# Stick-breaking queries, keys and values by token rows of 512 columns over three PSUM banks, with the scores of two head pairs in one item

## The chip, the cores and the metric

The kernel runs on one NeuronCore of a Trainium2 chip (trn2). The metric is the device time of one execution in microseconds (us). One execution is also recorded by the hardware profiler; all rows shown here come from that one. The engines are PE (TensorE, matmuls; PEld are its weight loads), DVE (VectorE), ACT (ScalarE), POOL (GpSimd) and SP (SyncE, which issues the loads). Each engine works through its own list of instructions in order and waits on semaphores.

## The reference

Two transformer blocks of two layers each, 256 tokens, 1024 features. The change touches only the hybrid mixer of the first block, which runs twice (layers 0 and 1). What it computes there, cut to what matters (y_a, left out, is the gated delta rule on the dn_ columns):

```python
def hybrid_mixer(h, w_in, conv_w, a_log, dt_bias, dn_out_norm, sb_q_norm, sb_k_norm, w_branch_a, w_branch_b, w_out):
    dn_qkv, dn_z, dn_b, dn_a, sb_q, sb_k, sb_v, gate_a, gate_b = split_cols(h @ w_in)
    ...
    qb = rmsnorm(to_heads(sb_q, 8, 128), sb_q_norm)      # per head of 128
    kb = rmsnorm(to_heads(sb_k, 8, 128), sb_k_norm)
    vb = to_heads(sb_v, 8, 128)
    o_b = stick_breaking_attention(qb, kb, vb)
    y_b = o_b @ w_branch_b
    return (sigmoid(gate_a) * y_a + sigmoid(gate_b) * y_b) @ w_out

def stick_breaking_attention(q, k, v):    # s < t
    z = q @ k.T * scale
    log_1mb = -softplus(z)                # masked
    survive = reverse_cumsum(log_1mb) - log_1mb
    return exp(log_sigmoid(z) + survive) @ v
```

## The kernel before

Every product is an f32 product made of three fp32r matmuls: weight and activation are each split into a high and a low part, and PE adds hi·hi, hi·lo and lo·hi in PSUM (lines 421 to 423). The weights stream in as **items** of 2048 columns per partition, 1 MB each. An item passes through a ring of three slots: SP loads `raw`, ACT makes `w_hi` (`split_hi`, line 402), DVE makes `w_lo` (`split_lo`, line 408), PE multiplies. On ACT, `split_hi` of item j+3 is the last thing of item j, since it waits until PE has used item j; on DVE, `split_lo` of item j+2 stands in item j (from item 27 on that of item j+3).

The list MIX1 gives the 42 items of the first block's mixer. Items 0 to 14 are z, beta/alpha and the k, q, v of the delta rule. Then, before the change: items 15 and 16 are `sbq`, `sbk` (queries and keys of two heads, 256 columns), 17 and 18 the same for the next two heads, 19 and 20 `svr` (512 columns of the values, first and second half of the 1024 features), 21 to 24 again `sbq`, `sbk`, `sbq`, `sbk`, 25 and 26 `svr`; 27 to 30 are `gb` (gate b), 31 to 34 `b` (branch b), 35 and 36 `z`, 37 to 40 `ga`, 41 `a`. An `sbq` or `sbk` item is made by `tokens`: for each of the two token tiles 8·3 matmuls of 256 columns into one half of a bank. Items of 512 columns are made by `by_weight_rows`: for each token tile 4·3 matmuls of 512 columns into a bank of its own; two such items (h = 0 and h = 1) fill the pair of banks, and `s_pair` tells when the first token tile of the pair is complete, `s_used` when the item is.

The code for each engine is one loop over the items, written by hand: what an engine does around item j is chosen by comparisons with j. That list, with the semaphores, is the whole order; no scheduler moves anything. The parts of the stick stage, for a head pair r of 0 to 3:

- norm of q or k: ACT squares the bank (line 2084), DVE sums (2366), ACT takes the root (2086), DVE inverts and scales into `sb_tok` (2375), PE turns it by four transposes into bank 5 (`turn_sb_pe`, 1856), DVE copies it out with its gain (`sb_ready_dve`, 2383). Bank 5 is one, so a turn waits for the copy of the turn before (`s_sbr`).
- scores on PE at the end of item `SBK[r] + 2`; absolute value, exponential and logarithm on ACT at `+ 3` (`stick_logs_act`, 2152 to 2156); softplus on DVE at `+ 3` (2390); cumulative sums on PE at `+ 4`; exponential on ACT at `+ 5` (2161); product with the values on PE at `+ 5`; `ob_hi` on ACT (2167) and `ob_lo` on DVE (2397) at `+ 6`.

From item 28 on (LEVEL0) PE also does step j-28 of the delta rule at the end of item j. Step 2 writes into banks 6 and 7, which the scores of pairs 0 and 2 also use, so it waits until `ob_lo` of pair 2 is out (`s_oblo`, 6). The sigmoid of gate b stands on ACT at the end of item 30 (line 2104).

## Time and profile before

| | us |
|---|---|
| median of three runs | 2599.41 (2598.93 to 2600.7) |
| the profiled execution | 2599.58 |
| its span, first to last instruction | 2597.7 |
| PE busy | 2586.5 |
| DVE busy | 2028.6 |
| ACT busy | 1544.6 |
| POOL busy | 121.4 |

The time outside the span is 1.9 us. PE's granted clock is 1.000 of full speed (2.4 GHz) over the span. In a timeline row the first number is the start in us from the start of the span, the second the duration. The duration of a matmul overlaps with the next ones; how fast PE gets through them is read from the difference of the starts. The stick stage of layer 0 lies between 280 and 420 us. In layer 1 the same rows stand 693.1 us later (the square of item 21 starts at 336.86 and at 1029.98).

### The profile page before, as it was taken

To read this page: it belongs to the slowest core of one execution; us is meant where nothing else is said; L and a number is where in the kernel's file an instruction comes from. 1 tells how busy PE (TensorE), PEld (TensorE's weight loads), DVE (VectorE), ACT (ScalarE), POOL (GpSimd) and SP (SyncE) were. 2 spreads that over 40 slices of the span, in tenths; PEclk is the share of its full clock that TensorE was granted. 3 is DMA by queue.
4 is the path that set the end of the run, shared out by engine and by line. 5 is a ranking of instruction groups with operands and counts; after the bars stand their busy time and mean duration, and the time that the engine had idled before them with its cause. 6 is when DMAs were issued, how large, how long until landed. Compare 5 with 4: busy or idle time off the path is not lost.

```text
span 2597.7 us, 34900 instructions
## 1 busy us (share of the span) xinstructions
PE 2586.5 (100%) x14184; PEld 2211.3 (85%) x14184; DVE 2028.6 (78%) x2078; ACT 1544.6 (59%) x1703; POOL 121.4 (5%) x148
## 2 busy tenths in 40 slices
PE   9999999999999999999999999999999999999999
PEld 7889998888888899888888889978888889988887
DVE  8887754698799686557998995676997996677987
ACT  6556774465565567645656555555656555655654
POOL 0000170000000004400000000000000000000000
PEclk9999999999999999999999999999999999999999
DMA  8646444466465555545747465544755646544662
GB/s 260 227 152 214 155 155 170 145 227 225 150 230 173 171 164 166 178 143 178 237 164 233 161 204 181 161 146 154 243 195 188 209 162 189 161 146 148 215 229 105
DMA packets 354876, 475.03 MB, mean 183 GB/s; under 512 B 28758, under 2 KB 279966, under 8 KB 354462
## 3 DMA queue, kind: packets, MB, share of 16 engines
q1 hardware_dynamic: 349246, 469.86, 55.1%
q8 instruction: 113, 1.85, 0.3%
q10 hardware_dynamic: 4416, 1.90, 0.3%
q0 software_dynamic: 1056, 1.05, 0.3%
q14 instruction: 45, 0.37, 0.0%
HBM read 467.13 MB, written 5.64 MB: 182 GB/s over the span
## 4 chain that ended last, share of the span: by engine, by line
PE 97%; ACT 1%; DVE 1%; DMA 0%; SPq 0%; issue 0%; DVEq 0%; ACTq 0%
PE bank L421 29%; PE bank L423 29%; PE bank L422 29%; PE bank L1020 1%; PE bank L565 1%; PE bank L1909 1%; PE bank L1885 1%; DMA raw<-in_ffn_w_in 0%; PE bank L2790 0%; PE bank L2737 0%; PE bank L2726 0%; ACT w_hi L402 0%; PE bank L1833 0%; PE bank L1832 0%; PE bank L1856 0%; PE bank L2747 0%
## 5 line engine op out<-in xcount | busy, mean ns | idle before, releaser
L421 PE MATMUL bank<-w_hi,xn_hi 128*128 128x512 f32 (+2 forms) x1856 | 704.4, 380 | 1.4 <-DVE xn_lo L537 0.8
L423 PE MATMUL bank<-w_hi,xn_lo 128*128 128x512 f32 (+2 forms) x1856 | 691.9, 373 | 0.0
L422 PE MATMUL bank<-w_lo,xn_hi 128*128 128x512 f32 (+2 forms) x1856 | 691.0, 372 | 0.0
L408 DVE TENSOR_TENSOR w_lo<-raw,w_hi 128x2048 fp32r<-128x2048 f32 (+2 forms) x190 | 411.6, 2168 | 217.3 <-ACT w_hi L402 216.7
L1157 ACT ACTIVATE w_hi<-raw 128x2048 fp32r<-128x2048 f32 x192 | 367.3, 1913 | 135.6 <-DMA raw<-in_ffn_w_out 39.7
L402 ACT ACTIVATE w_hi<-raw 128x2048 fp32r<-128x2048 f32 (+2 forms) x198 | 358.0, 1809 | 147.8 <-PE bank L423 146.6
L1265 DVE TENSOR_TENSOR w_lo<-raw,w_hi 128x2048 fp32r<-128x2048 f32 x192 | 438.4, 2284 | 1.0 <-ACT w_hi L1157 0.9
L421 PEld LDWEIGHTS bank<-w_hi,xn_hi 128*128 128x128 f32 x1856 | 349.7, 188 | 64.5 <-issue 5.2
L423 PEld LDWEIGHTS bank<-w_hi,xn_lo 128*128 128x128 f32 x1856 | 349.5, 188 | 61.3
L422 PEld LDWEIGHTS bank<-w_lo,xn_hi 128*128 128x128 f32 x1856 | 350.0, 189 | 56.4
L421 PE MATMUL bank<-w_hi,hid_hi 128*128 128x512 f32 x704 | 278.1, 395 | 0.0
L423 PE MATMUL bank<-w_hi,hid_lo 128*128 128x512 f32 x704 | 274.7, 390 | 0.0
L422 PE MATMUL bank<-w_lo,hid_hi 128*128 128x512 f32 x704 | 274.2, 389 | 0.0
L421 PE MATMUL bank<-xn_hi,w_hi 128*128 128x256 f32 (+1 forms) x736 | 212.0, 288 | 0.0
L423 PE MATMUL bank<-xn_hi,w_lo 128*128 128x256 f32 (+1 forms) x736 | 208.1, 283 | 0.0
L422 PE MATMUL bank<-xn_lo,w_hi 128*128 128x256 f32 (+1 forms) x736 | 208.1, 283 | 0.0
L423 PEld LDWEIGHTS bank<-w_hi,hid_lo 128*128 128x128 f32 x704 | 132.1, 188 | 27.9
L421 PEld LDWEIGHTS bank<-w_hi,hid_hi 128*128 128x128 f32 x704 | 132.2, 188 | 26.6 <-DVE hid_lo L1284 0.5
L422 PEld LDWEIGHTS bank<-w_lo,hid_hi 128*128 128x128 f32 x704 | 132.4, 188 | 26.2
L423 PE MATMUL bank<-w_hi,x_mixed_lo 128*128 128x512 f32 x384 | 149.4, 389 | 0.0
L421 PE MATMUL bank<-w_hi,x_mixed_hi 128*128 128x512 f32 x384 | 149.4, 389 | 0.0
L422 PE MATMUL bank<-w_lo,x_mixed_hi 128*128 128x512 f32 x384 | 149.4, 389 | 0.0
(404 smaller groups left out, 3922.8 us busy)
## 6 DMA issues: line engine op xcount, KB each, us to landing
raw<-in_w_in SPq DMA_DIRECT2D x122, 1024.0 KB, 5.2
raw<-in_ffn_w_in SPq DMA_DIRECT2D x126, 512.0 KB, 5.4
raw<-in_ffn_w_out SPq DMA_DIRECT2D x44, 1024.0 KB, 5.2
raw<-in_ffn_w_down SPq DMA_DIRECT2D x44, 1024.0 KB, 5.2
raw<-in_ffn_w_gate SPq DMA_DIRECT2D x64, 512.0 KB, 4.3
raw<-in_ffn_w_up SPq DMA_DIRECT2D x64, 512.0 KB, 5.3
block<-in_ffn_w_in SPq DMA_DIRECT2D x48, 512.0 KB, 7.6
block<-in_ffn_w_gate SPq DMA_DIRECT2D x24, 512.0 KB, 6.6
```

The source lines that it names most:

```text
L402: act.activation(in_order(kind, slot, w_hi), as_loaded(kind, slot), ACT.Copy).then_inc(s_hi, 1)
L408: dve.tensor_tensor(in_order(kind, slot, w_lo), as_loaded(kind, slot), in_order(kind, slot, w_hi).bitcast(F32), ALU.subtract).then_inc(s_l ...
L421: pe.matmul(out, a_hi, b_hi, start=start, stop=False, skip_group_check=check)
L422: pe.matmul(out, a_hi, b_lo, start=False, stop=False, skip_group_check=check)
L423: return pe.matmul(out, a_lo, b_hi, start=False, stop=stop, skip_group_check=check)
L565: mm = pe.transpose(b4[2 * t + n][:, k, :], src[:, P * k:P * k + P], ident)
L1020: mm = pe.transpose(bank[6 + par][:, 256 * kk + P * t:256 * kk + P * t + P], hidden[par][:, t, P * kk:P * kk + P], ident)
L1157: act.activation(w_hi[p.slots[j]][:, :], src[:, :], ACT.Copy).then_inc(s_hi, 1)
L1265: dve.tensor_tensor(w_lo[p.slots[j]][:, :], src[:, :], w_hi[p.slots[j]][:, :].bitcast(F32), ALU.subtract).then_inc(s_lo, 1)
L1885: mm = pe.matmul(b[:, out], C[m], src, start=False, stop=True, skip_group_check=True)
L1909: mm = pe.matmul(b4[banks[h // 4]][:, h % 4, :], lhs(h), rhs(h), start=start, stop=stop)
```

## The change

1. The queries and keys come like the values: items 15 to 26 are now six pairs of 512 columns, `svr`, `sbq`, `sbk` (heads 0 to 3), `sbq`, `sbk`, `svr` (heads 4 to 7). All go through `by_weight_rows`; `tokens` is gone. The values are no longer collected in bank 2 by a doubled product; both token tiles have a bank.
2. The pairs rotate over banks 0, 1 and 2 (`PAIR_BANKS`). A pair waits for the last reader of each bank. The first one, item 15, starts in bank 0, which item 14 has used.
3. A norm now covers four heads of one token tile instead of two heads of both tiles: two norms in each of the items 18, 20, 22 and 24. The turn of the first tile stands between the halves of the next item, that of the second tile at its end. `sb_ready_dve` of the first tile stands at the end of DVE's next item, behind `split_lo`.
4. Scores: pairs 0 and 1 both in item 22, pairs 2 and 3 both in item 27 (`STICK`), each part of the stick stage at its distance from there: logarithms and softplus in 23 and 28, sums in 24 and 29, values in 25 and 30, `ob_hi` and `ob_lo` in 26 and 31.
5. `z` comes ahead of `b`: items 31, 32 and 33 to 36.

```diff
@@ -90,10 +90,11 @@
 
 MIX1 = ([("zr", 0), ("zr", 1), ("ba", 4096)] + [("k", 1024 + 256 * i) for i in range(4)] + [("q", 256 * i) for i in range(4)]
         + [("v", 2048 + 256 * i) for i in range(4)]
-        + [("sbq", 4112), ("sbk", 5136), ("sbq", 4368), ("sbk", 5392), ("svr", (6160, 0)), ("svr", (6160, 1)),
-           ("sbq", 4624), ("sbk", 5648), ("sbq", 4880), ("sbk", 5904), ("svr", (6672, 0)), ("svr", (6672, 1))]
-        + [("gb", (8208 + 512 * n, h)) for n in range(2) for h in range(2)] + [("b", (512 * n, h)) for n in range(2) for h in range(2)]
-        + [("z", (3584, h)) for h in range(2)] + [("ga", (7184 + 512 * n, h)) for n in range(2) for h in range(2)] + [("a", (0, 0))])
+        + [(kind, (at + 512 * n, h)) for kind, at, n in (("svr", 6160, 0), ("sbq", 4112, 0), ("sbk", 5136, 0),
+                                                         ("sbq", 4112, 1), ("sbk", 5136, 1), ("svr", 6160, 1)) for h in range(2)]
+        + [("gb", (8208 + 512 * n, h)) for n in range(2) for h in range(2)] + [("z", (3584, h)) for h in range(2)]
+        + [("b", (512 * n, h)) for n in range(2) for h in range(2)] + [("ga", (7184 + 512 * n, h)) for n in range(2) for h in range(2)]
+        + [("a", (0, 0))])
 
 OUT1 = [("a", (0, 1)), ("a", (512, 0)), ("a", (512, 1))] + [("out", 0), ("out", 2)] + [("out_half", i) for i in range(4, 8)]
 
...
@@ -1587,16 +1575,17 @@
         KINDS1 = [k for k, _ in MIX1]
         BY_DVE, BY_CONV = ("sbq", "sbk", "b"), ("k", "q", "v")
         READ_DVE = sum(k in BY_DVE for k in KINDS1[:-1])
-        UNREAD1 = [MIX1.index(("svr", (at, 0))) for at in (6160, 6672)]
-        READ_ACT = N1 - 1 - READ_DVE - 12 - len(UNREAD1)
-        BY_PAIRS = ("gb", "b", "z", "ga")
+        READ_ACT = N1 - 1 - READ_DVE - 12
+        BY_PAIRS = ("svr", "sbq", "sbk", "gb", "b", "z", "ga")
         PAIRS = [j for j in range(N1) if KINDS1[j] in BY_PAIRS and MIX1[j][1][1] == 1]
         PAIR0 = PAIRS[0] - 1
-        BANK_USERS = [j for j in range(PAIR0) if j - 1 not in UNREAD1]
+        PAIR_BANKS = ((0, 1), (0, 1), (2, 0), (1, 2), (0, 1), (2, 0)) + ((1, 0),) * (len(PAIRS) - 6)
+        SB = [j for j in PAIRS if KINDS1[j] in ("sbq", "sbk")]
+        STICK = (22, 22, 27, 27)
         K0, BA0, Q0, V0 = (KINDS1.index(k) for k in ("k", "ba", "q", "v"))
         GB0, B0, GA0 = (KINDS1.index(k) for k in ("gb", "b", "ga"))
-        SBQ, SBK, Z = ([j for j, k in enumerate(KINDS1) if k == kind] for kind in ("sbq", "sbk", "z"))
-        SBV = [j + 1 for j in UNREAD1 for _ in range(2)]
+        Z = [j for j, k in enumerate(KINDS1) if k == "z"]
+        SBV = [j for j in PAIRS if KINDS1[j] == "svr" for _ in range(2)]
         FIRST_COLUMNS = slice(3072, 3584)
 
         SPREAD0, PRODUCT0, VTURN0 = 13, 14, 14
...
+
+            return PAIR_BANKS[PAIRS.index(j if j in PAIRS else j + 1)]
 
         def wait_pair_bank(pe, l, j, t):
-            if j > PAIR0:
-                wait_read(pe, l, j - 2 + t)
+
+            b = pair_banks(j)[t]
+            for i in range(PAIRS.index(j + 1) - 1, -1, -1):
+                if b in PAIR_BANKS[i]:
+                    wait_read(pe, l, PAIRS[i] - 1 + PAIR_BANKS[i].index(b))
+                    return
+            if b < 2:
+                wait_read(pe, l, max(i for i in range(PAIR0) if bank1(i) == b))
             else:
-                former = max(i for i in BANK_USERS if bank1(i) == t)
-                wait_read(pe, l, former + (former in UNREAD1))
+                pe.wait_ge(s_egb, l * 2 + 2)
+                pe.wait_ge(s_dm, l * 4 + 4)
...
-                if j in BANK_USERS:
-                    wait_read(pe, l, BANK_USERS[BANK_USERS.index(j) - 2])
-                if j == UNREAD1[0]:
-                    pe.wait_ge(s_egb, l * 2 + 2)
-                    pe.wait_ge(s_dm, l * 4 + 4)
+                if j < PAIR0:
+                    wait_read(pe, l, j - 2)
                 if j == B0:
...
                 elif kind in BY_PAIRS:
                     h = MIX1[j][1][1]
                     for t in range(NT):
                         if h == 0:
                             wait_pair_bank(pe, l, j, t)
-                        mm = by_weight_rows(pe, slot, bank[t][:, :], h, t, *((ob_hi, ob_lo) if kind == "b" else (xn_hi, xn_lo)))
+                        mm = by_weight_rows(pe, slot, bank[pair_banks(j)[t]][:, :], h, t,
+                                            *((ob_hi, ob_lo) if kind == "b" else (xn_hi, xn_lo)))
                         if h == 1 and t == 0:
                             mm.then_inc(s_pair, 1)
+                        if j - 1 in SB and t == 0:
+                            turn_sb_pe(pe, l, 2 * SB.index(j - 1))
...
                 for r in range(4):
-                    if j == SBK[r] + 5:
+                    if j == STICK[r] + 3:
                         stick_out_pe(pe, l, r)
-                    if j == SBK[r] + 4:
+                    if j == STICK[r] + 2:
                         stick_sums_pe(pe, l, r)
-                    if j == SBK[r] + 2:
+                    if j == STICK[r]:
                         stick_scores_pe(pe, l, r)
-                    if j == SBQ[r] + 1:
-                        turn_sb_pe(pe, l, 2 * r)
-                    if j == SBK[r] + 1:
-                        turn_sb_pe(pe, l, 2 * r + 1)
+                if j - 1 in SB:
+                    turn_sb_pe(pe, l, 2 * SB.index(j - 1) + 1)
                 if j >= LEVEL0:
...
         def stick_scores_pe(pe, l, r):
-            pe.wait_ge(s_sbr, l * 8 + (2 * r + 2))
+            pe.wait_ge(s_sbr, l * 8 + 4 * (r // 2) + 4)
...
+            def sb_norms(j, t):
+                n = 2 * SB.index(j) + t
+                act.activation(sb_sq[:, :, :], b4[pair_banks(j)[t]], ACT.Square).then_inc(s_sbsq, 1)
+                act.wait_ge(s_sbss, l * 8 + (n + 1))
+                if n:
+                    act.wait_ge(s_readv, l * READ_DVE + n)
+                act.activation(sb_root[:, :], sb_ss[:, :], ACT.Sqrt, bias=eps_col[:, 1:2]).then_inc(s_sbroot, 1)
...
-                    if j == SBK[r] + 6:
+                    if j == STICK[r] + 4:
                         stick_out_act(act, l, r)
-                    if j == SBK[r] + 5:
+                    if j == STICK[r] + 3:
                         stick_weights_act(act, l, r)
-                    if j == SBK[r] + 3:
+                    if j == STICK[r] + 1:
...
                 if kind in BY_PAIRS:
                     if arg[1]:
-                        if kind != "b":
-                            wait_first_tokens(act, l, j)
-                            take_pair(kind, arg[0], 0)
-                        act.wait_ge(s_used, pm.base + (j + 1 + START))
-                        if kind != "b":
-                            take_pair(kind, arg[0], 1)
+                        for t in range(NT):
+                            if t:
+                                act.wait_ge(s_used, pm.base + (j + 1 + START))
+                            elif kind != "b":
+                                wait_first_tokens(act, l, j)
+                            if j in SB:
+                                sb_norms(j, t)
+                            elif kind != "b":
+                                take_pair(j, kind, arg[0], t)
                     b = None
                 else:
...
-                    if j == SBK[r] + 6:
+                    if j == STICK[r] + 4:
                         stick_out_dve(dve, l, r)
-                    if j == SBQ[r] + 2:
-                        sb_ready_dve(dve, l, 2 * r)
-                    if j == SBK[r] + 2:
-                        sb_ready_dve(dve, l, 2 * r + 1)
+                if j - 2 in SB:
+                    sb_ready_dve(dve, l, 2 * SB.index(j - 2) + 1)
                 for r in range(4):
-                    if j == SBK[r] + 3:
+                    if j == STICK[r] + 1:
                         stick_softplus_dve(dve, l, r)
...
-                if kind in ("sbq", "sbk"):
-                    sb_scale_dve(dve, l, j, n)
+                if j in SB:
+                    sb_scale_dve(dve, l, j, 0)
+                    sb_sums_dve(dve, l, 2 * SB.index(j) + 1)
+                    sb_scale_dve(dve, l, j, 1)
+                if j - 1 in SB:
+                    sb_ready_dve(dve, l, 2 * SB.index(j - 1))
...
         def sb_ready_dve(dve, l, n):
-            r, is_k = n // 2, n % 2
-            dst = (sq_, sk_)[is_k][:, 2 * r:2 * r + 2, :]
+            g, is_k, t = n // 4, n // 2 % 2, n % 2
+            dst = (sq_, sk_)[is_k][:, 4 * g:4 * g + 4, tok(t)]
             col = (V_SBQ, V_SBK)[is_k]
             dve.wait_ge(s_sbt, l * 8 + (n + 1))
-            dve.tensor_scalar(dst, pair[5], vecs[0][:, l, col:col + 1], float(P) ** 0.5 if is_k else 1.0, ALU.mult,
+            dve.tensor_scalar(dst, b4[5], vecs[0][:, l, col:col + 1], float(P) ** 0.5 if is_k else 1.0, ALU.mult,
                               ALU.mult).then_inc(s_sbr, 1)
```

What stands on the engines at the three places of which the prediction speaks (waits in brackets; `w_hi` is `split_hi`, `w_lo` is `split_lo`).

DVE around the first softplus, before: from the scaling of item 18's norm to the sum in item 21.

```order
L2375 TENSOR_TENSOR sb_tokens_122<-bank,sb_rnorm 128x512 [waits sb_turned]
L2383 TENSOR_SCALAR sb_qT<-bank,vecs_51 128x512 [waits sb_turned]
L2390 SCALAR_TENSOR_TENSOR stick_143<-bank,stick_143 128x384 [waits stick_logs]
L2390 SCALAR_TENSOR_TENSOR stick_143<-bank,stick_143 128x384
L408 TENSOR_TENSOR w_lo_69<-raw_63,w_hi_66 128x2048 [waits item_hi]
L2383 TENSOR_SCALAR sb_kT<-bank,vecs_51 128x512 [waits sb_turned]
L408 TENSOR_TENSOR w_lo_70<-raw_64,w_hi_67 128x2048 [waits item_hi]
L2390 SCALAR_TENSOR_TENSOR stick_144<-bank,stick_144 128x384 [waits stick_logs]
L2390 SCALAR_TENSOR_TENSOR stick_144<-bank,stick_144 128x384
L2366 TENSOR_REDUCE sb_sums<-sb_squares 128x4 [waits sb_squares]
```

The same on DVE now, from the second norm of item 22 to the end of item 23.

```order
L2355 TENSOR_REDUCE sb_sums<-sb_squares 128x4 [waits sb_squares]
L2361 RECIPROCAL sb_rnorm<-sb_root 128x4 [waits sb_root]
L2365 TENSOR_TENSOR sb_tokens_122<-bank,sb_rnorm 128x512 [waits sb_turned]
L2380 SCALAR_TENSOR_TENSOR stick_143<-bank,stick_143 128x384 [waits stick_logs]
L2380 SCALAR_TENSOR_TENSOR stick_143<-bank,stick_143 128x384
L2380 SCALAR_TENSOR_TENSOR stick_144<-bank,stick_144 128x384 [waits stick_logs]
L2380 SCALAR_TENSOR_TENSOR stick_144<-bank,stick_144 128x384
L409 TENSOR_TENSOR w_lo_70<-raw_64,w_hi_67 128x2048 [waits item_hi]
L2373 TENSOR_SCALAR sb_qT<-bank,vecs_51 128x4x128 [waits sb_turned] x2
```

Two softplus of pair 0 and two of pair 1 now stand together, ahead of `w_lo` of item 25 and the copies of the turned queries.

ACT around the first logarithms, before: `w_hi` of item 21 (end of item 18), then item 19 and the start of item 20.

```order
L402 ACTIVATE w_hi_66<-raw_63 128x2048 [waits item_used,slot0_loaded]
L2152 ACTIVATE stick_143<-bank 128x384 [waits stick_scores] x2
L2154 ACT_TABLE_LOAD
L2154 ACTIVATE stick_143<-stick_143 128x768
L2156 ACT_TABLE_LOAD
L2156 ACTIVATE stick_143<-stick_143,eps_col 128x768
L402 ACTIVATE w_hi_67<-raw_64 128x2048 [waits item_used,slot1_loaded]
L2089 ACTIVATE sb_v<-bank 128x512 [waits item_used]
```

ACT now: `w_hi` of item 25 (end of item 22), then item 23.

```order
L403 ACTIVATE w_hi_67<-raw_64 128x2048 [waits item_used,slot1_loaded]
L2140 ACTIVATE stick_143<-bank 128x384 [waits stick_scores] x2
L2142 ACT_TABLE_LOAD
L2142 ACTIVATE stick_143<-stick_143 128x768
L2144 ACT_TABLE_LOAD
L2144 ACTIVATE stick_143<-stick_143,eps_col 128x768
L2140 ACTIVATE stick_144<-bank 128x384 [waits stick_scores] x2
L2142 ACT_TABLE_LOAD
L2142 ACTIVATE stick_144<-stick_144 128x768
L2144 ACT_TABLE_LOAD
L2144 ACTIVATE stick_144<-stick_144,eps_col 128x768
L403 ACTIVATE w_hi_68<-raw_65 128x2048 [waits item_used,slot2_loaded]
```

The chain of pair 1 now stands directly behind that of pair 0, and `w_hi` of item 26 and the next norm behind both.

ACT around the sigmoid of gate b, before: item 30 and the copies of the delta step in item 31. The first row is `ob_hi` of pair 3; that of pair 2 stands two items earlier, in item 28.

```order
L2167 ACTIVATE ob_hi<-bank 128x256 [waits stick_out] x2
L2029 ACTIVATE gate_b<-bank 128x512 [waits pair_first_tokens]
L2029 ACTIVATE gate_b<-bank 128x512 [waits item_used]
L402 ACTIVATE w_hi_66<-raw_63 128x2048 [waits item_used,slot0_loaded]
L2104 ACT_TABLE_LOAD
L2104 ACTIVATE gate_b<-gate_b 128x2048
L2188 ACTIVATE dn_qT<-bank 64x8x64 [waits delta_pe]
L2188 ACTIVATE dn_qT<-bank 64x8x64
```

ACT now: from the weights of pairs 2 and 3 in item 30 to the delta step's copies in item 31.

```order
L2149 ACT_TABLE_LOAD
L2149 ACTIVATE stick_143<-bank 128x384 [waits stick_sums] x2
L2149 ACTIVATE stick_144<-bank 128x384 [waits stick_sums] x2
L2017 ACTIVATE gate_b<-bank 128x512 [waits pair_first_tokens]
L2017 ACTIVATE gate_b<-bank 128x512 [waits item_used]
L403 ACTIVATE w_hi_66<-raw_63 128x2048 [waits item_used,slot0_loaded]
L2092 ACT_TABLE_LOAD
L2092 ACTIVATE gate_b<-gate_b 128x2048
L2155 ACTIVATE ob_hi<-bank 128x256 [waits stick_out] x4
L2176 ACTIVATE dn_qT<-bank 64x8x64 [waits delta_pe]
L2176 ACTIVATE dn_qT<-bank 64x8x64
```

`ob_hi` of pairs 2 and 3 now stands behind the sigmoid.

## Rows read from the trace of the kernel before

**Rows 1.** The page, busy us of each engine; below it span and granted clock.
```profile
PE 2586.5 (100%) x14184; PEld 2211.3 (85%) x14184; DVE 2028.6 (78%) x2078; ACT 1544.6 (59%) x1703; POOL 121.4 (5%) x148
...
core 0: 2597.7 us, clock 1.000
```
**Rows 2.** Timeline of PE, item 15: start us, us, what, [idle before].
```profile
281.86 0.36 PE L421 MATMUL bank<-w_hi,xn_hi 128*128 128x256 f32 x1
282.06 0.28 PE L422 MATMUL bank<-w_lo,xn_hi 128*128 128x256 f32 x1
282.18 0.28 PE L423 MATMUL bank<-w_hi,xn_lo 128*128 128x256 f32 x1
...
287.69 1.02 PE L1816 MATMUL bank<-log_rows,consts 128*128 128x512 f32 x2
```
**Rows 3.** Timeline of PE, item 19 of 512 columns, a turn, item 20.
```profile
318.04 0.40 PE L423 MATMUL bank<-w_hi,xn_lo 128*128 128x512 f32 x1
318.27 0.39 PE L421 MATMUL bank<-w_hi,xn_hi 128*128 128x512 f32 x1
...
321.68 0.60 PE L1856 MATMUL bank<-consts,sb_tokens 128*128 128x128 f32 x4
322.04 0.47 PE L421 MATMUL bank<-w_hi,xn_hi 128*128 128x512 f32 x1
...
327.61 1.92 PE L1885 MATMUL bank<-stick,consts 128*128 128x256 f32 x12
```
**Rows 4.** Timeline of PE: scores of one pair, then the next item.
```profile
329.29 0.36 PE L1872 MATMUL bank<-stick_mask_r,ident_r 128*128 128x256 f32 x1
...
330.83 0.36 PE L421 MATMUL bank<-w_hi,xn_hi 128*128 128x256 f32 x1
```
**Rows 5.** Timeline of DVE: the convolution of item 14.
```profile
279.93 2.76 DVE L2293 SCALAR_TENSOR_TENSOR conv_acc<-bank,vecs,conv_acc 128x255 f32<-128x255 f32 x6 [0.61 <-ACT conv_acc L2075]
```
**Rows 6.** Timeline of ACT: a norm, then split_hi.
```profile
343.92 0.60 ACT L2084 ACTIVATE sb_squares<-bank 128x512 f32<-128x512 f32 x1 [2.51 <-PE bank L423]
...
345.48 1.90 ACT L402 ACTIVATE w_hi<-raw 128x2048 fp32r<-128x2048 f32 x1
```
**Rows 7.** Timeline of DVE: the same norm with split_lo in between.
```profile
344.55 0.69 DVE L2366 TENSOR_REDUCE sb_sums<-sb_squares 128x4 f32<-128x512 f32 x1 [2.31 <-ACT sb_squares L2084]
345.15 2.28 DVE L408 TENSOR_TENSOR w_lo<-raw,w_hi 128x2048 fp32r<-128x2048 f32 x1
...
347.60 0.69 DVE L2375 TENSOR_TENSOR sb_tokens<-bank,sb_rnorm 128x512 f32<-128x512 f32 x1
348.21 0.74 DVE L2383 TENSOR_SCALAR sb_qT<-bank,vecs 128x512 f32<-128x512 f32 x1
```
**Rows 8.** Timeline of ACT: the logarithms of one pair, then split_hi.
```profile
318.32 0.84 ACT L2152 ACTIVATE stick<-bank 128x384 f32<-128x384 f32 x2
319.22 1.28 ACT L2154 ACT_TABLE_LOAD   x1
...
323.56 1.90 ACT L402 ACTIVATE w_hi<-raw 128x2048 fp32r<-128x2048 f32 x1
```
**Rows 9.** Timeline of DVE: the softplus behind them.
```profile
323.68 1.02 DVE L2390 SCALAR_TENSOR_TENSOR stick<-bank,stick 128x384 f32<-128x384 f32 x2 [4.25 <-ACT stick L2156]
```
**Rows 10.** Timeline of PE: delta step 0 behind item 28, values of one pair and delta step 1 behind item 29.
```profile
390.02 1.20 PE L1916 MATMUL bank<-inv,l_t 32*32 32x32 f32 x64
...
396.74 0.59 PE L1894 MATMUL bank<-stick,sb_v 128*128 128x256 f32 x2
...
398.14 0.21 PE L1925 MATMUL bank<-dn_qT,inv_t 32*32 32x32 f32 x1
```
**Rows 11.** Timeline of ACT: ob_hi of a pair; the end of item 30.
```profile
398.93 0.66 ACT L2167 ACTIVATE ob_hi<-bank 128x256 fp32r<-128x256 f32 x2
...
405.05 0.60 ACT L2029 ACTIVATE gate_b<-bank 128x512 f32<-128x512 f32 x1 [2.12 <-PE bank L423]
...
408.81 1.92 ACT L2104 ACTIVATE gate_b<-gate_b 128x2048 f32<-128x2048 f32 x1
```

More of the change, by code:

```diff
@@ L1482, in build @@
         sb_sq = put("sb_squares", [4, P], at=shared + 51200)
-        sb_tok = [put(f"sb_tokens{r}", [NT, 256], at=shared + 49152 + 4096 * r) for r in range(2)]
+        sb_tok = [put(f"sb_tokens{r}", [4, P], at=shared + 49152 + 4096 * r) for r in range(2)]
         Mi = put("l_t", [NT, HEADS, P], at=shared + 57344)
@@ L1661, in parts @@
                     return [(slot_view(slot, 4, 512), rows(a[w][l])[:, 4 * h:4 * h + 4, column:column + 512])]
-                if kind == "svr":
-                    column, h = at
-                    return [(slot_view(slot, 4, 512), rows(a["w_in"][l])[:, 4 * h:4 * h + 4, column:column + 512])]
                 if kind == "out":
@@ L1853, in turn_sb_pe @@
                 pe.wait_ge(s_la, l * 4 + 2)
-            for h in range(2):
-                for t in range(NT):
-                    mm = pe.transpose(b4[5][:, 2 * h + t, :], sb_tok[n % 2][:, t, P * h:P * h + P], ident)
+            for h in range(4):
+                mm = pe.transpose(b4[5][:, h, :], sb_tok[n % 2][:, h, :], ident)
             mm.then_inc(s_sbt, 1)
```

49 lines of the change are left out of this document (13 added, 36 removed).

## The prediction

> **What bounds the kernel now.** The page comes first: PE is busy 2586.5 of 2597.7 us [rows 1]. The other engines have hundreds of us to spare in total, but PE has 11 us, so PE's list is the time: what the change takes out of it is gained, and every wait of PE that it makes is lost, unless it is covered. I then read PE's timeline in the stick stage, and there the duration column misleads. A matmul of 256 columns has 0.28 us and one of 512 has 0.39, but the starts are 0.12 and 0.23 us apart [rows 2, 3]; only the starts tell the price. There is no gap in that stage. Then the timelines of ACT and DVE in the same stage, for one question: how long is the chain between two PE instructions that depend on each other, and how much PE work lies between them. Before, a new part of the chain stands at each item, and PE never waits.
>
> **Part 1, the matmuls.** A queries or keys item goes from 48 matmuls of 256 columns to 24 of 512. By the starts, 48 times 0.12 is 5.76 us [rows 2]; 24 times 0.227 (0.23 rounded in the rows) is 5.45 [rows 3]. Whole items give the lower bound: 5.83 us for item 15, 5.57 for item 20, each with its restart [rows 2, 3]. So 0.26 to 0.31 us each; 8 items a layer, two layers: 4.2 to 5.0 us, and I take 5.0. The durations would have given 48 times 0.28 less 24 times 0.39, 4.1 us an item and 65 us in all; that is the trap. The count of transposes, scores, sums, norms, DMAs and splits stays. Four turns of a layer move to the middle of an item; a turn with its restart takes 0.36 us there [rows 3], and as many clusters at ends of items disappear, so I put this at nothing, plus or minus 0.5 a layer. SP's list is the same; its loads wait for `split_lo` of three items back, and 1 MB lands while PE does an item. z ahead of b moves two table loads of ACT to a place where ACT waits anyway; nothing.
>
> **Part 2, item 15.** It now starts in bank 0, which item 14 has just filled, where it used to take the bank of item 13. PE is ready at 281.86 [rows 2]; DVE's convolution of item 14 ends at 279.93 + 2.76 = 282.69 [rows 5]. Wait: 0.9 us a layer, with 0.1 for the semaphore.
>
> **Part 3, the second norm of items 18 and 20.** Let E be the end of item 18 on PE. The first tile is done 2.7 us before E, its square at E - 1.9 [rows 6]. DVE does its sums (0.6), `split_lo` of item 20 (2.2), the inverse and scaling (0.9) [rows 7], to E + 1.8; then the second tile's sums to E + 2.4, root 0.3, and ACT is free for `split_hi` of item 21 at E + 2.8, done at E + 4.7 [rows 6]. DVE's `split_lo` of item 21 waits for that and ends at E + 6.9, and `sb_ready` of the first tile stands behind it: E + 7.7 [rows 7]. PE, after 5.5 us of item 19 and 0.5 of the first turn, wants to make the second turn at E + 6.0. Queued behind it is all of PE. Wait 1.6 us, and the same at items 20 and 21: 3.2 a layer.
>
> **Part 4, item 23, the large one.** With E the end of item 22: the norm chain as above frees ACT at E + 4.6 (scores take 1.5 us a pair [rows 4] and are long there). Then come both logarithm chains, 5.2 us each from the first absolute value to the next `split_hi` [rows 8], four table loads of 1.28 included: E + 15.1. Softplus of pair 1 on DVE 1.0 [rows 9], `split_lo` of item 25 2.2, `sb_ready` 0.7 [rows 7]: E + 19.1. PE does 3.1 us of scores and 6.0 of item 23 with its middle turn, and stands at E + 9.1 before the second turn. Wait: 10.0 us a layer. Before, a single chain of 5.2 us lay on ACT, and the copy that PE's turn waited for stood ahead of it or behind one softplus only. After this stop PE is behind ACT and DVE, and I find no wait in items 24 to 28.
>
> The Trainium skill (ScalarE: Activation LUTs, What ACT_TABLE_LOAD costs) gives a switch of tables as about 1.28 us and a drain of about 1.38 on top. [Rows 8] show 1.28 and the exponential starting 1.30 us after the load's start, so the trace doesn't bear out the drain. By the page four loads would add 5.5 us a layer to this wait; the sum goes by the rows.
>
> **Part 5, item 29.** From the end E of item 27 PE has the scores of pairs 2 and 3 (3.1), item 28 (5.5) and delta step 0 (1.2 [rows 10]), to E + 9.8; its next matmul needs bank 1, read by ACT as gate b. ACT has from E + 0.2 `split_hi` (1.9), the chain of pair 2 without its first load (4.0), that of pair 3 (5.2), and then the read of 0.6 [rows 8, 11]: E + 12.0 with the semaphore. Wait 2.2 us.
>
> **Part 6, delta step 2 behind item 30.** It waits for `ob_lo` of pair 2, which used to be out two items before. ACT, after the end E of item 30: read 0.5, `split_hi` 1.9, table load 1.3, sigmoid 1.9, `ob_hi` of two heads 0.7 [rows 8, 11], and DVE 0.4 for the last `ob_lo` (the nearest row is a DVE operation of 512 columns at 0.69 [rows 7]; this one has 256): with 0.2 to start, E + 6.9. PE covers it with the values of two pairs, 1.4 us each [rows 10]: E + 2.8. Wait about 4.1 us. Queued behind it are the rest of step 2 and item 31; DVE's later delta steps wait for these, and their distance to PE stays what it was.
>
> **The sum.** Waits a layer: 0.9 + 3.2 + 10.0 + 2.2 + 4.1 = 20.4 us, 40.8 in both, since layer 1 runs the same list with the same distances. Less 5.0: +35.8. On the profiled execution's 2599.6 us that is 2635.4; the median of the runs, 2599.4, differs by 0.2. I say 2636. Since PE has no slack elsewhere, nothing gives this back.
>
> **The rivals.**
> - Only PE's list counts (faster). If every new wait were covered, the 4.2 to 5.0 us would stay: 2595. The point that decides is the turn at the end of item 23: its copy would have to be out 9.1 us after item 22, which is true only if DVE reached `sb_ready` without the softplus of pair 1. The order of the changed kernel puts it behind. For it speaks only that the trace of before has no wait of PE here to measure one by. The durations' 65 us (2535) hang on the same condition and on reading the wrong column.
> - The waits are half as long. Each of them is a difference of two long chains. If ACT is 2 to 3 us earlier everywhere than I have it (the norm's roots ahead of the logarithms are the softest part), items 19, 21 and 29 don't wait, item 23 waits 7 and step 2 waits 3: 11 us a layer, with item 15, less the gain: 2617.
> - PE's clock falls. Its granted clock is 1.000 over the span [rows 1], and no gap in this stage is there to show what a pause does. If it dropped to 1.2 GHz, half speed, after the 10 us stop, each half item run so would take 2.7 us more (twelve starts of 0.227 us doubled [rows 3]). Half an item after item 23 in both layers gives +5.4, 2641; a whole item there and half a one behind step 2 gives +16, 2652. The Trainium skill (TensorE: Matmul & The Clock Gate, Why this matters for your kernels) says that gaps of PE between matmul bursts bring the clock back to half; that is this rival. By that rule 2641 is the time; no run so far shows it.
> - The change doesn't do what it says. The list of the changed kernel has 384 matmuls fewer, 16 times 24, so part 1 is there.
>
> **How the numbers follow.** Forecast at full clock 2636: 0.50. The clock falls, about 2641: 0.32. Half waits, 2617: 0.12. All covered, 2595: 0.06. The range reaches from the half case to the longer form of the clock case, 2614 to 2652, which leaves out the last case and the tails. Faster by over 0.2% (5.2 us, about what a measurement of this kernel can tell from no change): 0.04, since the covered case sits at that edge. Within: 0.03. Slower: 0.93.
>
> **What would show it.** In the trace of the changed kernel: starts of the queries' matmuls 0.23 us apart (part 1). PE idle of 0.9 us ahead of item 15, released by the convolution; 1.6 us ahead of the turns that end items 19 and 21; some 10 us ahead of the turn that ends item 23, released by DVE's copy of the turned queries; 2 us at item 29, released by ACT's read of gate b; 4 us ahead of delta step 2, released by `ob_lo`. PE's busy time should fall or stay and its idle time rise from 11 to about 52 us. A granted clock below 1.000 and matmul starts 0.43 to 0.45 us apart behind the stops would show the clock case. I am wrong if the wait of item 23 is under 7 us, since half of the sum hangs on it, or if PE still has no gap in this stage.

## The result and the profile after

The changed kernel takes 2649.73 us (median of 4 runs, 2648.57 to 2649.79), the kernel before 2599.63 on the same chip: ratio 1.0191, 95% interval 1.0176 to 1.0206. It is 50.1 us slower; 36.4 were forecast. The first rows are the page's busy times and the span with the granted clock, to be read against [rows 1].

```profile
PE 2595.6 (98%) x13800; PEld 2200.5 (83%) x13800; DVE 2031.7 (77%) x2078; ACT 1526.7 (58%) x1689; POOL 107.2 (4%) x148
...
core 0: 2647.9 us, clock 0.992
```

PE's idle time is span less busy: 52.3 us, where it was 11.2. So 41.1 of the 50.2 us in the span are new waits. The other 9.1 are busy time, though PE has 384 matmuls fewer, and the clock is no longer 1.000. The list of PE's waits has, in its own columns, the total, the number of times and the longest:

```profile
PE bank L1844 <- DVE sb_qT L2373: 23.2, 4, 10.1
PE bank L1922 <- DVE ob_lo L2387: 8.6, 2, 4.3
PE bank L422 <- ACT gate_b L2017: 4.2, 2, 2.1
PE bank L1844 <- DVE sb_kT L2373: 3.8, 2, 1.9
PE bank L422 <- DVE conv_acc L2282: 1.5, 2, 0.7
```

None of these five stood in the list of before. In the timeline of layer 0 they are, in order: item 15, the turns that end items 19, 21 and 23, item 29, and delta step 2 behind item 30.

```profile
282.62 0.47 PE L422 MATMUL bank<-w_hi,xn_hi 128*128 128x512 f32 x1 [0.74 <-DVE conv_acc L2282]
...
320.73 0.63 PE L1844 MATMUL bank<-consts,sb_tokens 128*128 128x128 f32 x4 [1.62 <-DVE sb_qT L2373]
...
334.71 0.63 PE L1844 MATMUL bank<-consts,sb_tokens 128*128 128x128 f32 x4 [1.93 <-DVE sb_kT L2373]
...
359.76 1.08 PE L1844 MATMUL bank<-consts,sb_tokens 128*128 128x128 f32 x4 [9.88 <-DVE sb_qT L2373]
...
402.83 0.47 PE L422 MATMUL bank<-w_hi,xn_hi 128*128 128x512 f32 x1 [2.11 <-ACT gate_b L2017]
...
425.78 1.51 PE L1922 MATMUL bank<-inv,l_t 64*64 64x64 f32 x12 [4.29 <-DVE ob_lo L2387]
```

They sum to 20.6 us; layer 1 has 0.74, 1.62, 1.92, 10.11, 2.11 and 4.29, 20.8. The chain behind the large one stands on ACT, timeline of item 23, and on DVE, the last three rows:

```profile
345.13 0.84 ACT L2140 ACTIVATE stick<-bank 128x384 f32<-128x384 f32 x2
346.03 1.28 ACT L2142 ACT_TABLE_LOAD   x1
347.32 0.85 ACT L2142 ACTIVATE stick<-stick 128x768 f32<-128x768 f32 x1
...
350.36 0.85 ACT L2140 ACTIVATE stick<-bank 128x384 f32<-128x384 f32 x2
...
355.59 1.89 ACT L403 ACTIVATE w_hi<-raw 128x2048 fp32r<-128x2048 f32 x1
...
355.71 1.02 DVE L2380 SCALAR_TENSOR_TENSOR stick<-bank,stick 128x384 f32<-128x384 f32 x2 [4.21 <-ACT stick L2144]
...
356.65 2.29 DVE L409 TENSOR_TENSOR w_lo<-raw,w_hi 128x2048 fp32r<-128x2048 f32 x1
358.87 0.74 DVE L2373 TENSOR_SCALAR sb_qT<-bank,vecs 128x512 f32<-128x512 f32 x1
```

Two chains of 5.23 us each follow one another (345.13, 350.36, 355.59), each with two table loads of 1.28 us like the one at 346.03, and the copy that PE waits for, at 358.87, stands behind the softplus of pair 1 (355.71) and a `split_lo`.

The busy time is explained by PE's timeline behind that wait:

```profile
361.49 0.63 PE L424 MATMUL bank<-w_hi,xn_lo 128*128 128x512 f32 x1
361.92 0.63 PE L422 MATMUL bank<-w_hi,xn_hi 128*128 128x512 f32 x1
...
363.56 0.39 PE L423 MATMUL bank<-w_lo,xn_hi 128*128 128x512 f32 x1
363.79 0.39 PE L424 MATMUL bank<-w_hi,xn_lo 128*128 128x512 f32 x1
```

The starts are 0.43 us apart up to 363.2, and 0.23 afterwards. The column of the granted clock (the number behind the five busy columns) has 0.50 there, 1.2 GHz. The first row is the wait, then what follows:

```profile
349.90:359.70 9.80, 0.00 (x0) 0.00 (x0) 4.92 (x6) 7.45 (x8) 8.23 (x12) 0.67 0.00 0
359.70:363.00 3.30, 3.24 (x10) 2.79 (x11) 0.75 (x1) 0.00 (x0) 2.59 (x6) 0.50 0.86 305
```

### The profile page after: what moved, and what is told of

The parts are those of the page before. It is cut to its first block, busy times and chain, and to the rows that moved or that the text cites. A ratio compares the mean times of both kernels' runs of the same rounds, so it can differ in the third digit from the quotient of the medians.

```text
span 2647.9 us, 34108 instructions
## 1 busy us (share of the span) xinstructions
PE 2595.6 (98%) x13800; PEld 2200.5 (83%) x13800; DVE 2031.7 (77%) x2078; ACT 1526.7 (58%) x1689; POOL 107.2 (4%) x148
## 4 chain that ended last, share of the span: by engine, by line
PE 93%; DVE 3%; ACT 2%; ACTq 1%; issue 1%; DVEq 0%
PE bank L422 28%; PE bank L424 28%; PE bank L423 28%; PE bank L1008 1%; DVE w_lo L409 1%; PE bank L553 1%; PE bank L1897 1%; ACT w_hi L403 1%; PE bank L1873 1%; ACTq L2141 0%; PE bank L2780 0%; PE bank L2727 0%; PE bank L2716 0%; DVE sb_sums L2355 0%; ACT L2142 0%
## 5 line engine op out<-in xcount | busy, mean ns | idle before, releaser
L422 PE MATMUL bank<-w_hi,xn_hi 128*128 128x512 f32 (+2 forms) x1728 | 685.3, 397 | 7.9 <-ACT gate_b L2017 4.2
L424 PE MATMUL bank<-w_hi,xn_lo 128*128 128x512 f32 (+2 forms) x1728 | 671.4, 389 | 0.0
L423 PE MATMUL bank<-w_lo,xn_hi 128*128 128x512 f32 (+2 forms) x1728 | 670.6, 388 | 0.0
L422 PEld LDWEIGHTS bank<-w_hi,xn_hi 128*128 128x128 f32 x1728 | 326.4, 189 | 76.8 <-issue 11.7
L424 PEld LDWEIGHTS bank<-w_hi,xn_lo 128*128 128x128 f32 x1728 | 325.9, 189 | 67.3
L423 PEld LDWEIGHTS bank<-w_lo,xn_hi 128*128 128x128 f32 x1728 | 326.7, 189 | 61.3
```

The costliest lines, as they stand in the source:

```text
L422: pe.matmul(out, a_hi, b_hi, start=start, stop=False, skip_group_check=check)
L423: pe.matmul(out, a_hi, b_lo, start=False, stop=False, skip_group_check=check)
L424: return pe.matmul(out, a_lo, b_hi, start=False, stop=stop, skip_group_check=check)
```

## The experiments

All runs are of edited versions of the changed kernel. Two theories stand against each other. **Waits and clock**: PE's list is the time, each wait is a difference of two chains that a move of one instruction shortens, and the half clock behind the long ones is the rest. **Work on ACT and DVE**: these engines are the bound of the stage, and a wait that is taken away at one item comes back at the next.

**1. The copy ahead of softplus and split_lo.** DVE's `sb_ready` of a pair's first tile moves from the end of its item to the start.

```diff
                 if j - 2 in SB:
                     sb_ready_dve(dve, l, 2 * SB.index(j - 2) + 1)
+                if j - 1 in SB:
+                    sb_ready_dve(dve, l, 2 * SB.index(j - 1))
...
-                if j - 1 in SB:
-                    sb_ready_dve(dve, l, 2 * SB.index(j - 1))
             return out1_dve(dve, pm, po, l)
```

> The changed kernel with one move on DVE: the copy of the first tile's turned queries or keys (sb_ready) stands at the start of DVE's items 19, 21, 23 and 25, ahead of softplus and split_lo, not at their end. Theory (order on DVE): the waits of 1.6, 1.9 and 10 us ahead of the second turns go, 27 us in both layers, and the slow clock behind them with it, some 6 us; the double chain of logarithms leaves about 1 us of wait at the sums of item 24; items 15 and 29 and delta step 2 keep theirs. 2619 us. Rival (the double chain of logarithms is too long wherever the copy stands): the wait of 10 us only moves to items 24 and 25, and no more than 10 us go: 2640.

Measured: 2625.02 us (2623.51 to 2626.11), ratio 1.0096 (1.0081 to 1.0111), nearer to the first theory, 6 us above its number. The three waits at the ends of items 19, 21 and 23, 13.4 us a layer, are gone; in their place stand two of 1.2, in the middle of item 25 and behind it, and the profile still has 10.4 us of clock where the theory took 6 off the 11.7 of the change: the stops of 2.11 us at item 29 are followed by half speed in both layers here. The first of the two new waits is for the scaled tokens:

```profile
359.95 0.66 PE L1844 MATMUL bank<-consts,sb_tokens 128*128 128x128 f32 x4 [1.23 <-DVE sb_tokens L2365]
```

**2. The scores apart again.** The scores of pairs 1 and 2 go back to an item of their own; columns and banks stay as in the change.

```diff
-        STICK = (22, 22, 27, 27)
+        STICK = (22, 23, 26, 27)
```

> The changed kernel with only part 4 taken back: the scores of the four head pairs in items 22, 23, 26 and 27, so that one chain of logarithms stands between two splits. Theory: the wait ahead of item 23's second turn falls from 10 to about 5.4 us (one chain and one softplus fewer, one pair of scores fewer on PE), the waits at item 29 and delta step 2 go with the slow clock behind the latter (6 us), the waits at items 15, 19 and 21 stay, and some 2 us a layer may come at item 25: about 2626 us. Rival (the new order of the norms, not the double scores, makes the large wait): the wait at item 23 stays near 10 us and the time is above 2635.

Measured: 2622.34 us (2619.37 to 2622.71), ratio 1.0087 (1.007 to 1.0104). The wait of item 23 falls from 9.9 to 4.75 us, by one chain of 5.2, and those at item 29 and at step 2 are gone altogether. The waits of items 15, 19 and 21 stay as they were (0.74, 1.62, 1.90), and the 2 us a layer that the theory allowed for at item 25 didn't come. So the joined scores cost half of the wait at item 23 and all of the two later ones. The profiled execution is the fastest of the four, 3 us under their median (clock 0.998, the others 0.996 to 0.997), so what its trace shows of the clock is less than usual.

**3. Both moves.**

> Both moves together: sb_ready first on DVE, scores in items 22, 23, 26 and 27. Theory: of the waits only the 0.7 us at item 15 is left for certain, and PE's list is shorter by about 3 us (16 items of 0.26 us less, against eight turns with a restart in the middle of an item): 2598 to 2604 us. Rival (waits move on to the next chain): 2610 or more, with waits of several us ahead of turns 25.

Measured: 2604.49 us (2603.99 to 2604.74, 10 runs), ratio 1.0018 (1.0008 to 1.0027). Together they take 45 of the 50 us; the theory's range ended at 2604. The trace has 1.94 us left in the middle of item 25 of layer 0, 1.93 in layer 1. The scaled tokens that PE waits for stand behind a `split_lo` (DVE's rows first, then PE's):

```profile
354.88 2.28 DVE L409 TENSOR_TENSOR w_lo<-raw,w_hi 128x2048 fp32r<-128x2048 f32 x1
...
357.32 0.69 DVE L2365 TENSOR_TENSOR sb_tokens<-bank,sb_rnorm 128x512 f32<-128x512 f32 x1
...
358.07 0.66 PE L1844 MATMUL bank<-consts,sb_tokens 128*128 128x128 f32 x4 [1.94 <-DVE sb_tokens L2365]
```

One more wait stands in the list of this run's waits, 1.20 us at line 1882, the values of pair 0, in layer 1 alone (at 1058.53). In layer 0 PE comes to the values later, since the clock has fallen behind the 1.94 us, and finds the weights ready.

**4. The clock by itself.** At the end of item 23 PE does 76 matmuls with zeros into a free bank; nothing reads them.

```diff
+                if j == 23:
+                    pe.wait_ge(s_readv, l * READ_DVE + 6)
+                    for i in range(76):
+                        pe.matmul(bank[2][:, 0:T], zeros[:, :], xn_hi[:, i % KC, :], start=True, stop=True)
                 if j - 1 in SB:
                     turn_sb_pe(pe, l, 2 * SB.index(j - 1) + 1)
```

> The changed kernel with 76 matmuls of zeros by 256 columns (about 9.1 us by the starts of 0.12 us) put on PE into the free bank 2 during the stop at the end of item 23; nothing that is computed changes. Clock theory: the stop of 10 us makes the clock fall to half for the next 3.5 to 4.7 us of work, at 1.8 and 2.4 us lost; with PE busy through most of the stop the matmuls of item 24 start 0.23 us apart at once, and the time falls by about 4 us to 2645.5. If the slow starts come from something else that the stop does (the burst of loads behind it, for instance), the time stays at 2649.7 or rises by what the filler overruns.

Measured: 2648.21 us (2647.13 to 2649.43). The edit works where it stands: 0.72 us of the wait is left in layer 0 and 0.94 in layer 1, and the clock behind it is 1.00 in this run's windows (rows 2 and 3, one for each layer):

```profile
350.00:360.00 10.00, 10.00 (x79) 9.72 (x79) 3.65 (x5) 9.00 (x9) 8.29 (x13) 1.00 0.00 0
360.00:363.00 3.00, 2.28 (x15) 1.91 (x14) 2.00 (x3) 0.00 (x0) 2.46 (x4) 1.00 0.39 88
...
1079.00:1083.00 4.00, 4.00 (x21) 3.34 (x21) 0.84 (x2) 0.70 (x2) 2.94 (x8) 1.00 0.81 262
...
334.00:340.00 6.00, 5.21 (x18) 4.25 (x19) 1.40 (x2) 1.08 (x2) 4.67 (x8) 0.72 0.56 179
1120.00:1126.00 6.00, 5.76 (x18) 4.62 (x19) 2.96 (x3) 3.56 (x5) 0.00 (x0) 0.72 0.01 3
```

But the windows of the last two rows have half-clock stretches that the first profile of the change didn't have at these places, behind pauses of 1.94 and 2.11 us. They give back most of what the filler won. By its median alone (1.5 us under the changed kernel, of 4 expected) the run shows nothing; only the windows show that a busy PE keeps its clock through the stop.

**5. The three waits left in the third run.** Beside both moves, the first half of the last key norm is scaled ahead of `split_lo`, and banks 0 and 1 change places, so that item 15 begins on the bank of item 13.

```diff
-        PAIR_BANKS = ((0, 1), (0, 1), (2, 0), (1, 2), (0, 1), (2, 0)) + ((1, 0),) * (len(PAIRS) - 6)
+        PAIR_BANKS = ((1, 0), (1, 0), (2, 1), (0, 2), (1, 0), (2, 1)) + ((0, 1),) * (len(PAIRS) - 6)
...
+                if j == SB[3]:
+                    sb_scale_dve(dve, l, j, 0)
                 if 1 <= j <= LATE and j != GATES_ACT:
                     split_lo(dve, pm, j + 2)
...
                 if j in SB:
-                    sb_scale_dve(dve, l, j, 0)
+                    if j != SB[3]:
+                        sb_scale_dve(dve, l, j, 0)
```

> The third run with both moves (2604.5 us) has three waits of the stick stage left in its trace: 1.94 us twice in the middle of item 25, where PE's turn waits for sb_tokens at line 2365 behind a 2.28 us split_lo at 354.88, 0.74 us twice at item 15 (conv_acc, line 2282), and a half-clock stretch at 358 to 363 that costs 1.7 us. This kernel adds two edits to it: the first half of the last key norm is scaled ahead of that item's split_lo, and banks 0 and 1 change places in the table of pair banks, so that item 15 begins on the bank that was read one item earlier. Theory (the whole loss of the change is these waits and the clock behind them): 2604.5 - 3.5 - 1.5 - 1.7 = 2597.8 us, and as the saving of the larger products is then all that is left, 2 us under the kernel before; the granted clock is 1.00 in both stick stages. Rival (the time is set by DVE's and ACT's work on the way, and a wait moved turns up at the next item): 2602 to 2605 us, with a new PE wait of 1 to 2 us in items 24 to 27.

Measured: 2607.46 us (2606.18 to 2608.4), ratio 1.0029 (1.0017 to 1.004); 3 us slower than the third run, 10 above the theory. The rival's mechanism is right here, with a larger price than it gave. The wait at item 15 is gone and that of item 25 is 0.3 us, but PE comes to the values earlier, and their weights are not earlier:

```profile
358.54 0.30 ACT L2025 ACTIVATE sb_root<-sb_sums,eps_col 128x4 f32<-128x4 f32 x1 [3.32 <-DVE sb_sums L2358]
...
360.66 1.28 ACT L2149 ACT_TABLE_LOAD   x1
...
362.59 1.19 PE L1882 MATMUL bank<-stick,sb_v 128*128 128x256 f32 x2 [3.40 <-ACT stick L2149]
```

In the third run the pause of 1.94 us covered most of the same chain, and in layer 1 the 1.20 us at the values was the rest of it; the theory had left that wait out. One long pause, 3.40 us in layer 0 and 3.41 in layer 1, has taken the place of these, and behind it the clock falls in both layers.

**6. The sigmoid of gate b one item later.**

```diff
-                if j == GB0 + 3:
+                if j == GB0 + 4:
                     act.drain()
```

> The sigmoid of gate b is issued one item later on ACT and nothing else is changed. In the profile of the changed kernel step 2 of the delta chain waits 4.29 us for ob_lo, whose ob_hi stands behind a 1.28 us table load and the 1.91 us sigmoid. The prediction put the whole wait on the sigmoid: if so, the wait falls by 3.2 to 1.1 us, the half clock behind it (3.4 us lost in each layer) goes too, and the time is 2649.7 - 6.4 - 6.8 = 2636.5 us. Rival, from the same rows: DVE is busy with split_lo from 421.34 to 423.63 us and can't begin ob_lo before that, so the wait falls from 4.3 to 3.0 us only, the half clock stays, and the time is 2647 us.

Measured: 2646.66 us (2646.6 to 2648.6). The wait falls to 3.07 us, as the rival said. ACT has `ob_hi` out early, but DVE is busy:

```profile
423.45 1.20 ACT L2155 ACTIVATE ob_hi<-bank 128x256 fp32r<-128x256 f32 x4
...
423.58 2.29 DVE L409 TENSOR_TENSOR w_lo<-raw,w_hi 128x2048 fp32r<-128x2048 f32 x1 [5.99 <-ACT w_hi L403]
425.91 1.42 DVE L2387 TENSOR_TENSOR ob_lo<-bank,ob_hi 128x256 fp32r<-128x256 f32 x4
...
426.81 1.43 PE L1922 MATMUL bank<-inv,l_t 64*64 64x64 f32 x19 [3.07 <-DVE ob_lo L2387]
```

**7. The changed kernel once more,** for a second profile.

> The changed kernel once more, unaltered, for a second profile. In the first one a 1.93 us pause in layer 0 left the granted clock at 1.00 and a 1.92 us pause at the same place of layer 1 was followed by 0.50. If the clock's fall at pauses of this length is decided by the program, both layers show the same as the first time. If it isn't, the stretches at half clock behind the 1.9 and 2.1 us pauses lie elsewhere in this profile, those behind the 10 and 4.3 us waits are there again, and the lists of waits agree within 0.1 us.

Measured: one run of 2652.55 us. The five rows of the list of waits agree within 0.1 us. The half clock behind the waits of 10 and 4.3 us is there again. At item 21 the two profiles differ. These are windows around it in layers 0 and 1, first of this run, then of the first profile of the change:

```profile
334.00:340.00 6.00, 5.34 (x19) 4.41 (x20) 1.26 (x2) 1.07 (x2) 4.67 (x8) 0.72 0.54 179
1051.00:1057.00 6.00, 4.08 (x17) 3.10 (x16) 3.27 (x3) 1.91 (x1) 5.29 (x6) 0.84 0.51 174
```

```profile
334.00:340.00 6.00, 5.29 (x26) 4.48 (x27) 2.56 (x4) 1.68 (x3) 4.67 (x8) 1.00 0.52 179
1051.00:1057.00 6.00, 5.11 (x18) 4.14 (x19) 1.50 (x3) 1.08 (x2) 4.93 (x8) 0.72 0.52 178
```

In layer 0 the same program with the same pause (1.93 and 1.92 us) once kept the clock and once lost it.

**8. Both halves of the norm ahead of split_lo.** To the fifth run's edits comes the second half of that norm, sums and scaling.

```diff
                 if j == SB[3]:
                     sb_scale_dve(dve, l, j, 0)
+                    sb_sums_dve(dve, l, 2 * SB.index(j) + 1)
+                    sb_scale_dve(dve, l, j, 1)
                 if 1 <= j <= LATE and j != GATES_ACT:
...
-                if j in SB:
-                    if j != SB[3]:
-                        sb_scale_dve(dve, l, j, 0)
+                if j in SB[:3]:
+                    sb_scale_dve(dve, l, j, 0)
                     sb_sums_dve(dve, l, 2 * SB.index(j) + 1)
                     sb_scale_dve(dve, l, j, 1)
```

> In the fifth run the waits that were edited are gone, but PE waits 3.40 us twice for the exponentials of the weights (line 2149): on ACT they stand behind the second root of item 24 (358.54 us), which waits for sums that DVE makes after a 2.28 us split_lo. Here both halves of that norm, sums and scaling, come ahead of the split_lo. Theory (the chain root, split_hi, table load, exponential simply starts earlier): the root ends 2.2 us earlier, the wait falls to 1.2 us in each layer, and with the half clock behind it gone (3.4 and 1.7 us in the fifth run) the time is 2607.5 - 4.4 - 5.1 = 2598 us. If the clock still falls behind a pause of 1.2 us: 2600 to 2603 us. Rival (DVE's split_lo, 2.2 us later now, is what PE waits for next): a wait for w_lo of over 0.5 us in item 26 or 27, and 2600 us or more.

Measured: 2599.36 us (2599.2 to 2599.59, 10 runs), ratio 0.9998 (0.9989 to 1.0007). The wait is 1.23 and 1.21 us, no half clock follows it, and PE waits for no `w_lo` there. The theory gave 2598.

**9. The first weights ahead of split_hi on ACT.**

```diff
-                    if j == STICK[r] + 3:
+                    if j == STICK[r] + 3 and r:
                         stick_weights_act(act, l, r)
...
+                if j == SB[3]:
+                    stick_weights_act(act, l, 0)
                 if j + 3 < N1:
                     split_hi(act, pm, j + 3)
```

> The run before this one with one more edit: on ACT the exponentials of the first weights are issued ahead of item 24's split_hi (1.90 us) and not behind it. Theory: they are ready at about 359 us, as PE comes for them, all waits that the change made in the stick stage are then under 0.5 us, the granted clock is 1.00 throughout both stages, and what is left is the gain of the larger products: 4 us of it as the third run's busy time showed (2586.5 of before against 2584.6 less 1.7 us lost to the clock), so 2595.9 us, 0.15% under the kernel before. Rival (the split_hi, now 2.15 us later, holds the split_lo of item 27 and with it PE's next weights, or the turns in mid-item eat the gain): 2598 to 2601 us, no difference from the kernel before.

Measured: 2596.79 us (2596.1 to 2597.48, 11 runs) against 2600.07 of before, ratio 0.9987 (0.9978 to 0.9996). This version beats both kernels; against before it is 3.3 us, little over 0.1%, but the interval leaves 1 out. Its page and clock, and those rows of the list of its waits that belong to the mixer and weren't there, or were shorter, before:

```profile
PE 2583.9 (100%) x13800; PEld 2191.4 (84%) x13800; DVE 2029.6 (78%) x2078; ACT 1526.7 (59%) x1689; POOL 116.8 (5%) x148
...
core 0: 2595.2 us, clock 1.000
```

```profile
PE bank L1844 <- DVE sb_tokens L2371: 0.6, 2, 0.3
PE bank L422 <- ACT gate_a L2017: 0.6, 2, 0.4
```

It keeps the 512 columns, the norms of four heads and the three banks. What it undoes is the joined scores. `z` stands ahead of `b` as in the change; no run tests that move by itself.

**The runs side by side.** The ninth run does the list of PE of the changed kernel at full clock in 2583.9 us of busy time. So for each profile, idle time over the 11.2 us of before is what the waits cost, and busy time over 2583.9 what the clock costs; the saving of the matmuls is 2586.5 less 2583.9, 2.6 us. (The fourth run is left out: its filler is in its busy time.) The columns are good to about 1 us: the one half-clock stretch of the third run costs 1.7 us by its windows, where the table has 0.7. Each row is one execution, and the clock differs between executions: the second run's is 3 us under its median.

| run | waits | clock | saving | span against 2597.7 |
|---|---|---|---|---|
| the change | +41.1 | +11.7 | -2.6 | +50.2 |
| the change again (7) | +40.4 | +15.3 | -2.6 | +53.1 |
| sigmoid later (6) | +39.5 | +12.2 | -2.6 | +49.1 |
| copy first (1) | +18.8 | +10.4 | -2.6 | +26.6 |
| scores apart (2) | +17.0 | +5.5 | -2.6 | +19.9 |
| both (3) | +6.4 | +0.7 | -2.6 | +4.5 |
| scaled first (5) | +6.6 | +4.7 | -2.6 | +8.7 |
| whole norm first (8) | +2.2 | +0.2 | -2.6 | -0.2 |
| weights first (9) | +0.1 | 0 | -2.6 | -2.5 |

The theory of work on ACT and DVE was right once, in the fifth run, where a new wait came up at the next chain. As the bound of the stage it is out: these engines have as much to do in the ninth run as in the change (DVE 2029.6 against 2031.7 us, ACT 1526.7 in both), and the waits are gone by order alone.

## Where the prediction was right and where not

The sign and the mechanism are right, and 2649.7 lies in the range. The size is 14 us short: +35.8 was the sum, +50.2 came. The difference is 11.7 of clock, 2.4 of a saving put too high, and 0.3 of waits. The number that was given, 2636, is of the case at full clock, which didn't come. That the result lies in the range is owed to the clock rival, and by little: the range ended at 2652, and the changed kernel's single execution in run 7 took 2652.55.

- **The waits, parts 2 to 6.** 20.4 us a layer were forecast, 20.6 and 20.8 measured. One by one, forecast and measured in layer 0: item 15, 0.9 and 0.74; item 19, 1.6 and 1.62; item 21, 1.6 and 1.93; item 23, 10.0 and 9.88; item 29, 2.2 and 2.11; step 2, 4.1 and 4.29. All had the place and the releaser that the prediction named. Durations of single instructions from the trace of before, added up along two chains in the order of the new list, were enough. The one wait that is off by 0.3 us is item 21's, and two `split_lo` of its chain account for it: they took 2.50 us (at 325.40) and 2.39 (at 331.51), where those of item 19's chain took 2.28 and 2.29. Why they were longer stays open.
- **Part 4's causes** are shown by the runs 1 and 2. Without the softplus and `split_lo` ahead of the copy the wait at the end of item 23 is gone; with one chain of logarithms in place of two it is 4.75. The drain that the Trainium skill (ScalarE: Activation LUTs, What ACT_TABLE_LOAD costs) adds to a table load isn't there after the change either: the load at 346.03 takes 1.28 us, the exponential starts at 347.32, and the second chain starts 5.23 us after the first, as in [rows 8].
- **Part 6** has the right size, but named the sigmoid as the only thing in the way. Run 6 shows that it is worth 1.2 us: DVE's `split_lo` of 2.29 us stood behind it and would have held `ob_lo` anyway. In a sum along the last chain one doesn't see the next-to-last.
- **Part 1** was put at 5.0 us; the busy time fell by 2.6. The rows of the ninth run, which has no wait in this stretch, show a part of it. A whole item without a turn goes from 281.83 to 287.39, 5.56 us, as forecast. Item 23, with a turn in the middle, is

```profile
337.36 0.47 PE L422 MATMUL bank<-w_hi,xn_hi 128*128 128x512 f32 x1
...
340.21 0.60 PE L1844 MATMUL bank<-consts,sb_tokens 128*128 128x128 f32 x4
340.57 0.48 PE L422 MATMUL bank<-w_hi,xn_hi 128*128 128x512 f32 x1
...
343.42 0.28 PE L1860 MATMUL bank<-stick_mask_r,ident_r 128*128 128x256 f32 x1
```

6.06 us, so the turn costs 0.50 in mid-item and not 0.36: each half takes 2.85 where half an item takes 2.78. The 0.36 of [rows 3] is the four transposes alone; the restart, which the prediction took to be in it, comes behind them. Eight times 0.14 is 1.1 us. The other step that failed is the choice of the upper bound: whole items gave 0.26 us each, 4.2 in all, and the row of whole items is the one that has the restarts in it. 4.2 less 1.1 is 3.1; what is left to 2.6 lies within what one profile differs from another, and no run isolates it. By the times of the ninth run the saving is 3.3 us.
- **The rival of the clock** is what happened, and giving the forecast at full clock 0.50 against 0.32 was the wrong choice. The place of its form at 2641, item 24 in both layers, was right, the price too high: 5.4 us, where the stretches from 359.76 and 1078.78 cost 1.7 and 2.3 us, taken as the time of their matmuls less that of the same ones at full clock. What this form left out were the stops of 4.3 and 1.9 us: of five half-clock stretches in the first profile three stand behind those, with 2.7 and 3.0 us (step 2) and 1.6 us (item 21 of layer 1) by the same count. The form at 2652 did count step 2, but put a whole slow item behind item 23, so that it came near the result by a sum whose parts were off in both directions. The rule of the Trainium skill that the prediction cited (TensorE: Matmul & The Clock Gate, Why this matters for your kernels), that pauses of PE between bursts bring the clock back to half, is borne out by all 20 pauses of 3.07 us and more in the stick stages of these runs. By that rule the stop that the prediction itself put at 4.1 us belonged into the form at 2641 too.
- **"Nothing gives this back"** holds: with all waits gone (run 9) the time is the list's again. But run 5 shows that the waits aren't a sum either: most of the 1.94 us and the 0.74 us of a layer were taken away, and one of 3.40 came.

## What to carry to other kernels

Where one engine has no slack, count an added wait as the difference of two chains in the new order, instruction by instruction; here that was exact to 0.3 us. Then add the clock: here each stop that half speed followed cost 1.6 to 3.0 us more, and one of 1.92 us (1.6) hardly less than one of 9.88 (1.7). When waits are mended, follow the next chain before the run: a wait that goes lets PE reach the next one earlier. And putting two parts of a chain of dependent instructions into one item saved no instruction here; it doubled the chain that one wait had to cover.
